# Who releases the final gathers of expert results: VectorE after its branch, or GpSimd by a count of stores

## The edit

GpSimd loads the flag once it is ready and waits for `y_stored` to reach 144, or 272 if the flag is set; it then does a multiplication of 8 columns and waits for it, and issues the four gathers. `passes_done` and VectorE's memset go. VectorE no longer waits for the stores at the end of a pass, and it loads the flag in the first pass ahead of the expert loop rather than behind the last expert. Each of the four gathers has a semaphore of its own, and each of the four additions waits for its own gather, where the first of a pair waited for both.

```diff
-        yA_ready, yD_ready, y_stored, passes_done, ya_in, out_ready, out_done = (
-            sem("yA_ready"), sem("yD_ready"), sem("y_stored"), sem("passes_done"),
-            [sem(f"ya_in{t}") for t in range(NT)],
+        yA_ready, yD_ready, y_stored, ya_in, out_ready, out_done = (
+            sem("yA_ready"), sem("yD_ready"), sem("y_stored"), 
+            [sem(f"ya_in{j}") for j in range(2 * NT)],
             sem("out_ready"), sem("out_done"))
...
-            pool.wait_ge(passes_done, 1)
+            pool.wait_ge(flag_ready, 1)
+            more = pool.value_load(flag[0:1, 0:1], min_val=0, max_val=1)
+            pool.wait_ge(y_stored, more * (16 * NE) + 16 * (NE + 1))
+            lk.link(g.tensor_tensor(st[:, 0:8], st[:, 72:80], st[:, 72:80], ALU.mult))
             for t in range(NT):
                 for k in range(2):
                     j = NT * k + t
                     pool.indirect_dma_start(ya[:, j, :], None, scr_yg,
-                                            bass.IndirectOffsetOnAxis(ap=row[:, j:j + 1], axis=0)).then_inc(ya_in[t], 16)
+                                            bass.IndirectOffsetOnAxis(ap=row[:, j:j + 1], axis=0)).then_inc(ya_in[j], 16)
...
                 gathered(0)
+                more = None
+                if ps == 0:
+                    dve.wait_ge(flag_ready, 1)
+                    more = dve.value_load(flag[0:1, 0:1], min_val=0, max_val=1)
                 with dve.Fori(0, NE - 1) as e:
                     expert(e, False)
                 expert(NE - 1, True)
-                dve.wait_ge(y_stored, 16 * (NE * (ps + 1) + 1))
-
-            expert_pass(0)
-            dve.wait_ge(flag_ready, 1)
-            more = dve.value_load(flag[0:1, 0:1], min_val=0, max_val=1)
+                return more
+
+            more = expert_pass(0)
             with dve.If(more > 0):
                 expert_pass(1)
-            v.memset(rt[:, 0:16], 0.0).then_inc(passes_done, 1)
             for t in range(NT):
                 for k in range(2):
                     j = NT * k + t
-                    if k == 0:
-                        dve.wait_ge(ya_in[t], 32)
+                    dve.wait_ge(ya_in[j], 16)
                     if k:
                         lk.wait()
```

## The program it belongs to

```python
def moe_swiglu(x, router, w_gate, w_up, w_down):
    b, s, d = x.shape
    t = x.reshape(b * s, d)
    probs = jax.nn.softmax((t @ router).astype(jnp.float32), axis=-1)
    top_p, top_i = lax.top_k(probs, TOP_K)
    top_p = top_p / jnp.sum(top_p, axis=-1, keepdims=True)
    gates = jnp.sum(jax.nn.one_hot(top_i, N_EXPERTS, dtype=jnp.float32) * top_p[..., None], axis=1)
    out = jnp.zeros((b * s, d), jnp.float32)
    for e in range(N_EXPERTS):
        out = out + gates[:, e:e + 1] * swiglu(t, w_gate[e], w_up[e], w_down[e]).astype(jnp.float32)
    return out.astype(x.dtype).reshape(b, s, d)
...
        h = h + moe_swiglu(xn2, moe_router[i], moe_w_gate[i], moe_w_up[i], moe_w_down[i])
```

## Baseline

| what | value |
|---|---|
| time, median of 3 runs | 1533.73 us |
| the profiled execution | 1534.89 us |
| span of the profiled execution | 1533.0 us |
| mean granted TensorE clock | 0.965 |
| TensorE (PE) busy | 1408.2 us, 92% |
| VectorE (DVE) busy | 1167.9 us, 76% |
| ScalarE (ACT) busy | 956.5 us, 62% |
| GpSimd (POOL) busy | 168.3 us, 11% |
| `L721 POOL DMA_INDIRECT ya<-scratch_yg,row` | x4, 3.8 us busy, idle before 976.9 us, released by DVE L1402 |

### Profiler output for the unedited kernel

The page is one execution under the profiler, slowest core; times in us unless marked ns, Lnnn a source line. Parts: engine busy times, 40 slices in busy tenths (PEclk is TensorE's granted clock), DMA queues, the critical chain, the costliest instruction groups (busy, mean ns, idle before and its releaser), DMA issues.

```text
span 1533.0 us, 19573 instructions
## 1 busy us (share of the span) xinstructions
PE 1408.2 (92%) x7079; PEld 1189.4 (78%) x7079; DVE 1167.9 (76%) x990; ACT 956.5 (62%) x843; POOL 168.3 (11%) x239
## 2 busy tenths in 40 slices
PE   7399898999999699999999999999999999999993
PEld 6278788998878588878878878878878877887882
DVE  5287476545466588888888888888888888889883
ACT  5134533444534477777787777777777777777771
POOL 4421499000211010000000000000000000000000
PEclk9698999999998899999999999999999999999997
DMA  8843344555442599999989989989999998998982
GB/s 306 354 123 98 122 153 144 185 192 188 150 131 69 192 365 393 370 342 394 394 321 396 393 323 394 394 321 396 394 337 380 396 383 331 394 388 333 393 329 98
DMA packets 201518, 450.62 MB, mean 294 GB/s; under 512 B 10144, under 2 KB 33152, under 8 KB 201312
## 3 DMA queue, kind: packets, MB, share of 16 engines
q1 hardware_dynamic: 198624, 442.82, 78.3%
q0 software_dynamic: 2848, 7.21, 2.0%
HBM read 427.85 MB, written 20.97 MB: 293 GB/s over the span
## 4 chain that ended last, share of the span: by engine, by line
issue 65%; PE 24%; DVE 4%; DMA 2%; SPq 2%; ACT 1%; POOL 1%; POOLq 0%; DVEq 0%
PE psum L1442 7%; PE psum L1443 7%; PE psum L1444 7%; DVE llo L989 2%; DMA ringA<-in_w_in 1%; SPq L375 1%; SPq L374 1%; PE psum L1431 1%; PE psum L1549 1%; DMA par<-in_params 1%; PE psum L1548 1%; PE psum L1506 1%; ACT lhi L767 0%; ACT xs L746 0%; POOL scratch_xg L715 0%
## 5 line engine op out<-in xcount | busy, mean ns | idle before, releaser
L1274 DVE TENSOR_TENSOR wlo<-ringM,whi 128x2048 fp32r<-128x2048 f32 x240 | 547.2, 2292 | 87.8 <-ACT whi L914 87.7
L914 ACT ACTIVATE whi<-ringM 128x2048 fp32r<-128x2048 f32 x240 | 458.4, 1916 | 93.8 <-PE psum L1444 93.7
L1442 PE MATMUL psum<-whi,xgh 128*128 128x512 f32 x896 | 354.5, 396 | 6.3 <-DVE wlo L1274 6.3
L1444 PE MATMUL psum<-whi,xgl 128*128 128x512 f32 x896 | 349.4, 390 | 0.0
L1443 PE MATMUL psum<-wlo,xgh 128*128 128x512 f32 x896 | 348.8, 389 | 0.0
L989 DVE TENSOR_TENSOR llo<-ringA,lhi 128x1024 fp32r<-128x1024 f32 x122 | 167.6, 1416 | 155.7 <-ACT lhi L767 155.4
L767 ACT ACTIVATE lhi<-ringA 128x1024 fp32r<-128x1024 f32 x122 | 122.5, 1053 | 195.2 <-PE psum L1444 154.5
L1274 DVE TENSOR_TENSOR wlo<-ringA,whi 128x2048 fp32r<-128x2048 f32 x96 | 218.9, 2292 | 21.4 <-ACT whi L914 20.7
L1442 PEld LDWEIGHTS psum<-whi,xgh 128*128 128x128 f32 x896 | 168.3, 188 | 43.3 <-DVE wlo L1274 9.2
L1444 PEld LDWEIGHTS psum<-whi,xgl 128*128 128x128 f32 x896 | 168.1, 188 | 36.0
L914 ACT ACTIVATE whi<-ringA 128x2048 fp32r<-128x2048 f32 x96 | 184.3, 1920 | 18.2 <-PE psum L1444 18.0
(11 more groups left out here) (300 smaller groups left out, 1708.7 us busy)
## 6 DMA issues: line engine op xcount, KB each, us to landing
ringM<-in_moe_w_up SPq DMA_DIRECT2D x96, 1024.0 KB, 7.7
ringM<-in_moe_w_down SPq DMA_DIRECT2D x80, 1024.0 KB, 6.9
ringM<-in_moe_w_gate SPq DMA_DIRECT2D x64, 1024.0 KB, 7.5
ringA<-in_moe_w_gate SPq DMA_DIRECT2D x48, 1024.0 KB, 6.7
ringA<-in_moe_w_down SPq DMA_DIRECT2D x32, 1024.0 KB, 7.5
ringA<-in_w_in SPq DMA_DIRECT2D x20, 1024.0 KB, 5.6
ringA<-in_moe_w_up SPq DMA_DIRECT2D x16, 1024.0 KB, 6.2
ringA<-in_ffn_w_gate SPq DMA_DIRECT2D x11, 1024.0 KB, 5.2
```

The costliest lines, as they stand in the source:

```text
L914: s.activation(whi[:, mt % RS, :], ringM[mt % RM], ACT.Copy).then_inc(whi_ready, 1)
L1274: v.tensor_tensor(wlo[:, mt % RS, :], ringM[mt % RM], whi[:, mt % RS, :].bitcast(F32), ALU.subtract).then_inc(wlo_ready, 1)
L1442: m(o, ah, bh, start=start, stop=False, skip_group_check=True)
L1444: return m(o, al, bh, start=False, stop=stop, skip_group_check=True)
```

## Expected

The prediction took the serial tail after the last expert, where TensorE has nothing to do, as what the change shortens: 3.6 us at the release plus 1.3 at the additions, 4.9 off 1533.7, gives 1528.8 us, between 1526.8 and 1531.3.

## Timing with the edit

New time over old: 0.9968, so close to no change.

The changed kernel takes 1528.73 us (median of 9 runs, 1527.77 to 1529.99), the kernel before 1533.5 us (median of 9, 1532.39 to 1535.09). The ratio is 0.9968 with a 95% interval of 0.9958 to 0.9979: 4.8 us faster, with 3.2 to 6.4 us inside the interval. The forecast was 1528.8 us; that it lies within 0.1 us of the median is chance, as single executions of one kernel spread over 2 us and more.

A forecast was written before the change was run, and what follows sets the result against it.

The forecast's parts named there:

- 3.6 us at the release: Tail after last expert: GpSimd waits for the store itself, so gathers start about 3.8 us earlier, counted as 3.6 us.
- where 0.4 had been put: GpSimd's release in the tail: a tiny operation and its wait stay, put at 0.4 us beside the old release's 0.3 us.
- 1.3 us at the additions: Tail additions: separate gather semaphores let the third run before the last landing, leaving one of 1.3 us behind it.
- Nothing at the loop's head: Ahead of VectorE's expert loop: the moved flag load falls into 2.10 us of idling for ScalarE and costs nothing.
- the longer load: Head of the expert loop: a flag load longer than VectorE's idle time delays the loop, by perhaps 1 us.
- The branch beside the store's flight: Tail after the last expert: VectorE's branch now runs beside the store's flight and the gathers.
- The slower end: Expert loop: held register or shifted code costs VectorE about 1 us per expert, giving some 1537 us; slower 0.04.

## Review

### Why the prediction was right

**What the gain is.** The kernel became 4.8 us faster (1533.5 to 1528.73 us, ratio 0.9968, 0.9958 to 0.9979). The main cause is that VectorE's jump over the unused second pass, and its flag load, no longer run between the landing of the last store and the first gather. With only VectorE's wait for that store moved behind load and branch, and VectorE still the one who releases GpSimd, the kernel took 1530.12 us beside 1533.65 us, and the first gather came 4.40 us instead of 7.67 us behind the store's issue. The smaller cause is that the additions no longer wait for their gathers in pairs: with the release changed in both, the additions took 11.87 us with a shared semaphore and 10.64 us with separate ones.

**3.6 us at the release.** The prediction read the 3.9 us between the store's landing and VectorE's memset as wait, flag load and branch, and counted 3.6 us of gain. Measured: 7.67 - 4.18 = 3.49 us in the trace, and with this part alone 1530.38 us beside 1533.65 us. The reading itself was tested by its pieces. With the load alone moved ahead of the loop the stretch fell by 0.74 us; with the branch alone left out it fell by 2.89 us and the time from 1534.3 to 1530.69 us. The prediction had not said which of the two was large; it is the branch. The size was nearly right in part by luck. The prediction's own working gave 3.8 us, and it counted 3.6 without saying why. Two terms came out otherwise: GpSimd needed 0.55 us from landing to gather where 0.4 had been put, and the store took 3.63 us to land and not 3.4. The second is not the work of the change: counted from the landing, the first gather came 4.3 us behind before and 0.55 us after, a gain of 3.7 us.

The trace shows the price of the branch and not its mechanism. The Trainium skill, "Runtime: NRT & Kernel Launch", section "Instruction fetch mechanics", states that "Branching breaks sequential prefetch": a taken branch to a page of instructions that is not loaded waits for a fetch of that page. A jump over a whole pass that costs 2.89 us is in keeping with this rule. So is the number of instruction packets in the whole execution, 20 before and 18 with VectorE's branch and second pass left out; two of them move between landing and memset before. But two also move in 2 us of that part of the tail with the branch left out, and leaving out code may save packets by itself, so this does not show what the branch waits for. The Trainium skill, "Advanced Engine Details and Errata", section "Control Flow Timing", gives about 108 ns for a compare-and-branch; leaving out this branch with the pass behind it saved 2.89 us, and for this jump the measurement decides.

**1.3 us at the additions.** The prediction said that the third addition runs before the last landing, and that one addition of 1.3 us is left behind it instead of two. Measured: 11.86 us from first gather to last addition became 10.64 us, a gain of 1.22 us. The picture held within 0.1 us: the fourth gather landed at about 1521.5 us (issued at 1516.06, 5.4 us on its way), just when the third addition ended, and one addition followed. The profile's chain goes by the third gather, with two additions behind it, because both paths are equally long here: the gathers start 1.24 us apart and an addition takes 1.28 us. Which of the two sets the gain, these traces can't tell. With the separate semaphores alone the kernel took 1532.2 us beside 1533.65 us, an interval (0.9983 to 1.0002) that just includes no change; the traces show the step, 1.12 us against a variant whose gathers landed as slowly and 1.23 us (11.87 - 10.64) between the two kernels that differ in these semaphores alone.

**Nothing at the loop's head.** The prediction let the moved flag load fall into the 2.10 us in which VectorE idles for ScalarE. After the change the idle time there is 2.10 us, released by ScalarE as before, and so it is with the load alone moved. The load's price of 0.7 to 1.0 us is well below 2.10 us, so the longer load that was to cost perhaps 1 us was not put to the test.

**The branch beside the store's flight.** VectorE's branch was to run beside the store's flight and the gathers, and it did. After the change VectorE ended its last copy at 1507.98 us, and its first addition, at 1516.57 us, was released by its gather. With the wait for the store moved behind load and branch, VectorE's memset came 4.05 us after the store's issue, and the profile has it released by the store's landing: load and branch, 3.63 us by their two prices, had ended by then.

**The slower end.** A register held through the loop, or shifted code, was to cost VectorE about 1 us in each expert. From the head of the loop's weight parts to the last copy of results it took 965.44 us before (1509.58 - 544.14) and 965.48 us after (1507.29 - 541.81). It did not happen: the 0.04 us between them is for all eight experts together.

**What stays open.** That the branch waits for its instructions to be fetched is not something these traces prove; neither a shorter jump nor a branch that is not taken was tried.

### What to carry to other kernels

When an engine has to wait for a DMA and also to load a flag and branch, let it branch first and wait behind it: here the 3.6 us then run beside the store's 3.6 us of flight, whichever engine does the releasing. Look for this where an engine has a wait for a DMA and the profile still calls its idle time "issue", as it did with the 7.42 us ahead of VectorE's memset: the landing did not end that idle time, and something that the profile does not count as busy stood behind it. And give each DMA of a row its own semaphore where a serial chain consumes them one by one. Here that gave 1.2 us; the spacing of the DMAs (1.24 us) and the work on each (1.28 us) were nearly equal, so this case does not say which of them bounds the gain.

### What the runs showed that I had not expected

- Out of the 3.9 us between a landing and a one-line memset, 2.89 us went with one branch past code that never ran, and 0.74 us with the load of one flag.
- Gathers of 128 rows land unevenly: the one that ended the chain took 5.37 to 6.22 us from issue to landing in the eight kernels traced. That spread of 0.85 us is most of the smaller gain (1.2 us), so two tails can be compared only with the landing time beside them.
- Two profiled executions differed by 2.33 us before they reached any changed code, half of the whole gain. The difference of the spans, 7.0 us, would have overstated the change; the tails, 4.71 us, did not.
